# Stick-breaking stage: who makes the high and low parts of a head pair's result

## The diff under test

ScalarE copies the bank of pairs 0 to 4 to SBUF, into the queries' place QB, which also frees the bank for TensorE. GpSimd copies it from there to HH and subtracts HH from it into HL. The last pair, 5, goes as before. TensorE's wait before it overwrites a bank is now for ScalarE's copy instead of for HL; ScalarE and VectorE wait for GpSimd's work before the last pair, so that the counts of parts keep their order.

```diff
+            pool.wait_ge(sems["hl"], split_done("B.mix", 1))
+            for g in range(NT - 1):
+                pool.wait_ge(sems["sb_pair"], g + 1)
+                pool.tensor_copy(HH[:, g, :], QB[:, g, :]).then_inc(sems["hh"], 1)
+                pool.wait_ge(sems["hh"], split_done("B.mix", g + 2))
+                pool.tensor_tensor(HL[:, g, :], QB[:, g, :], HH[:, g, :].bitcast(F32), ALU.subtract).then_inc(sems["hl"], 1)
             load_keys(2)
...
                     if c == 0 and g >= 2:
-                        pe.wait_ge(sems["hl"], split_done("B.mix", g))
+                        pe.wait_ge(sems["sb_pair"], g - 1)
...
             def pair_out(g):
                 act.wait_ge(sems["sb_o"], 2 * g + 2)
-                A(HH[:, g, :], PS[:, SB_OUT[g % 2], :], ACT.Copy).then_inc(sems["hh"], 1)
+                if g < NT - 1:
+                    A(QB[:, g, :], PS[:, SB_OUT[g % 2], :], ACT.Copy).then_inc(sems["sb_pair"], 1)
+                else:
+                    act.wait_ge(sems["hh"], split_done("B.mix", NT))
+                    A(HH[:, g, :], PS[:, SB_OUT[g % 2], :], ACT.Copy).then_inc(sems["hh"], 1)
...
-                    if n % 2 == 1 and n >= 3:
-                        mix_lo("B.mix", g + 1, PS[:, SB_OUT[(g - 1) % 2], :], g - 1)
                     weights(n)
                 split_lo(R0["B.out"] + 1)
+                dve.wait_ge(sems["hl"], split_done("B.mix", NT))
                 mix_lo("B.mix", NT + 1, PS[:, SB_OUT[(NT - 1) % 2], :], NT - 1)
```

More of the change, by code:

```diff
@@ L111 @@
 out_ready ow par_in gains_in pool_mm pool_s pool_z qd rcnt_in rk rope_cos rope_done rope_in
-df_b rows_in rows_tr rq rs rsc rv sb_z sb_half sb_keep sb_beta sb_first sb_scan sb_w sb_t sb_at sb_o
+df_b rows_in rows_tr rq rs rsc rv sb_z sb_half sb_keep sb_beta sb_first sb_scan sb_w sb_t sb_at sb_o sb_pair
 lv_t sc_act sc_dve sc_k sc_ws spread sig silu sq sqa sqrt ss st tile t1 gated0 u_mm u_sb uh ul vn vr_mm xf zeroed vrow vtr w_sb
```

## The computation

```python
def stick_breaking_attention(q, k, v):
    ...
    for blk in range(S // SB_BLOCK):          # SB_BLOCK = 128
        ...
        z = jnp.einsum('bthd,bshd->bhts', q[:, t0:t1], kb) * scale
        before = s_idx < t_idx
        log_beta = jax.nn.log_sigmoid(z)
        log_1m_beta = jnp.where(before, jax.nn.log_sigmoid(-z), 0.0)
        tail = lax.cumsum(log_1m_beta, axis=3, reverse=True) - log_1m_beta
        a = jnp.where(before, jnp.exp(log_beta + tail), 0.0)
        outs.append(jnp.einsum('bhts,bshd->bthd', a.astype(vb.dtype), vb))
    return jnp.concatenate(outs, axis=1).reshape(B, S, H * Dh)
...
        y = jnp.concatenate([mix, cross], axis=-1) @ w_out[i]
```

## Baseline

| | before |
|---|---|
| time, median of 3 runs | 2056.13 us (2056.03 to 2057.82) |
| the profiled execution: its time, its span | 2056.67 us, 2054.8 us |
| busy over the span: TensorE, VectorE, ScalarE, GpSimd | 98%, 53%, 36%, 11% |
| shares of the chain that ended last: TensorE, VectorE, ScalarE | 91%, 5%, 2% |
| scans of KEEP (VectorE): first and last start | 866.7 us, 917.3 us |
| granted TensorE clock, mean | 0.997 of full speed |

### One profiled run, no edit

How to read it: one execution, slowest core, us unless ns; L and a number is a source line. 1 busy time by engine, 2 the same in 40 slices (tenths; PEclk the granted TensorE clock), 3 DMA queues, 4 the chain that set the end, 5 groups by cost and what they waited for, 6 DMA issues and landing times.

```text
span 2054.8 us, 27336 instructions
## 1 busy us (share of the span) xinstructions
PE 2018.2 (98%) x11013; PEld 1679.6 (82%) x11013; DVE 1096.8 (53%) x1411; ACT 737.8 (36%) x1043; POOL 227.6 (11%) x205
## 2 busy tenths in 40 slices
PE   8999999999999999989999999999999999999998
PEld 7887788888888888878888888888888778888886
DVE  4674775655354453493735445465775435444453
ACT  6444544422222242585412222332673432222221
POOL 4000222400000130003200000322102010000002
PEclk9999999999999999999999999999999999999999
DMA  6221002122222322103222222334222112222221
GB/s 256 82 102 62 23 23 79 66 103 102 102 82 101 123 83 84 60 2 123 82 103 103 85 99 102 107 130 143 83 76 110 62 62 93 92 102 102 92 91 62
DMA packets 28332, 186.91 MB, mean 91 GB/s; under 512 B 3536, under 2 KB 3664, under 8 KB 6480
## 3 DMA queue, kind: packets, MB, share of 16 engines
q1 hardware_dynamic: 25200, 173.48, 23.4%
q0 software_dynamic: 2320, 11.01, 1.6%
q10 hardware_dynamic: 720, 1.11, 0.2%
HBM read 181.39 MB, written 2.10 MB: 89 GB/s over the span
## 4 chain that ended last, share of the span: by engine, by line
PE 91%; DVE 5%; ACT 2%; DMA 1%; issue 1%; POOL 0%; ACTq 0%; DVEq 0%; SPq 0%; POOLq 0%
PE PS L596 89%; DVE Y L2291 1%; DVE KEEP L2675 1%; DMA STG<-weights 1%; DVE WL L2291 1%; DVE Y L2288 1%; ACT WH L1567 1%; DVE Y L2675 0%; DMA MX<-mem_t 0%; PE PS L823 0%; POOL SQA L480 0%; PE PS L625 0%; DVE HL L2291 0%; DVE SQ L2291 0%; ACT Y L1567 0%
## 5 line engine op out<-in xcount | busy, mean ns | idle before, releaser
L596 PE MATMUL PS<-HH,WH 128*128 128x512 f32 x1544 | 608.8, 394 | 1.0 <-DVE HL L2291 0.8
L596 PE MATMUL PS<-HH,WL 128*128 128x512 f32 x1544 | 602.2, 390 | 0.0
L596 PE MATMUL PS<-HL,WH 128*128 128x512 f32 x1544 | 591.7, 390 | 0.0
L1567 ACT ACTIVATE WH<-STG 128x2048 fp32r<-128x2048 f32 (+2 forms) x168 | 307.3, 1830 | 518.7 <-PE PS L596 516.5
L2291 DVE TENSOR_TENSOR WL<-STG,WH 128x2048 fp32r<-128x2048 f32 (+1 forms) x160 | 358.3, 2240 | 244.7 <-ACT WH L1567 244.5
L596 PEld LDWEIGHTS PS<-HH,WH 128*128 128x128 f32 x1544 | 290.3, 188 | 65.5 <-issue 5.0
L596 PEld LDWEIGHTS PS<-HH,WL 128*128 128x128 f32 x1544 | 290.4, 188 | 60.4
L596 PEld LDWEIGHTS PS<-HL,WH 128*128 128x128 f32 x1544 | 290.5, 188 | 59.7 <-issue 0.7
L596 PE MATMUL PS<-UPH,WH 128*128 128x512 f32 x832 | 324.4, 390 | 1.4 <-DVE UPL L2288 1.4
L596 PE MATMUL PS<-UPH,WL 128*128 128x512 f32 x832 | 324.0, 389 | 0.0
L596 PE MATMUL PS<-UPL,WH 128*128 128x512 f32 x832 | 323.9, 389 | 0.0
(11 more groups left out here) (319 smaller groups left out, 1991.8 us busy)
## 6 DMA issues: line engine op xcount, KB each, us to landing
STG<-weights SPq DMA_DIRECT2D x159, 1024.0 KB, 4.8
KEY_STG<-weights POOLq DMA_DIRECT2D x4, 1024.0 KB, 6.0
XT<-x_t SPq DMA_DIRECT2D x2, 1024.0 KB, 10.1
KEY_X<-mem_t POOLq DMA_DIRECT2D x2, 1024.0 KB, 5.2
out_t<-Y SPq DMA_DIRECT2D x8, 256.0 KB, 2.0
STG<-weights SPq DMA_DIRECT2D x4, 256.0 KB, 5.6
MX<-mem_t ACTq DMA_DIRECT2D x4, 256.0 KB, 7.6
CON<-consts SPq DMA_DIRECT2D x1, 1024.0 KB, 7.3
```

The source lines that it names most:

```text
L596: return pe.matmul(o, l, r, start=start, stop=stop, **kw)
L1567: return act.activation(o, i, f, **kw)
```

## Forecast, written ahead of the run

The prediction took VectorE to bound the stick-breaking stage: 2.6 us removed and 7.6 us added by GpSimd collisions give net +5.0 us on 2056.1 us, so 2061.1 us, range 2053.4 to 2064.5.

## Timing with the edit

About level: a run takes 0.2% more time than it did.

| | before | after |
|---|---|---|
| time, median of 19 runs each | 2056.98 us (2055.57 to 2059.98) | 2061.55 us (2059.52 to 2063.91) |
| ratio after / before, 95% interval | | 1.002, [1.0014, 1.0026] |
| profiled execution: time, span | 2056.67 us, 2054.8 us | 2060.35 us, 2058.6 us |
| busy: VectorE, GpSimd | 1096.8 us, 227.6 us | 1101.2 us, 242.1 us |

The kernel became slower by 0.2%; by the interval that is 2.9 to 5.4 us.

What follows compares the result with a forecast made beforehand.

Steps and rivals of the forecast that it cites:

- VectorE sets the pace of the stage: Stick-breaking stage: waits run through VectorE nearly without a break, about 9.3 us per pair; ScalarE and TensorE wait for it.
- Removed: 4 x 0.66 = 2.6 us: Stick-breaking stage: low-part subtraction HL leaves VectorE's chain, 0.66 us for each of pairs 0 to 3, 2.6 us saved.
- The fifth pair costs and gains nothing: Pair 4, stick-breaking stage: TensorE is already busy with the output products, so nothing was counted for it.
- Added: 4 x 1.9 = 7.6 us, the full length of GpSimd's two operations: Stick-breaking stage: VectorE waits about the length of GpSimd's copy (0.62 us) and subtraction (1.27 us), 7.6 us over four pairs.
- Net +5.0 us, 2061.1 us: Whole kernel: removed and added time together make it 5.0 us slower, from 2056.1 to 2061.1 us.
- The other side: GpSimd gets its turns in VectorE's gaps, 2053.2 us: Stick-breaking stage, rival: GpSimd runs in VectorE's gaps, saving four or five subtractions, about 2053.2 us; no separate chance given.
- That the scans might not collide: Stick-breaking stage, same rival's alternative: VectorE's scans do not collide with GpSimd, about 2053.2 us; no separate chance given.

## Review

### Why the prediction was right

The main cause of the slowdown: VectorE, which the stick-breaking stage waits for, loses 1.43 us per head pair to GpSimd's copy and subtraction, because they read SBUF while VectorE works on two SBUF operands (its two weight products of a step take 2.90 us in the chain of waits instead of 1.47); it saves only 0.60 us per pair by handing its own subtraction over. Shown three ways: the changed kernel with the reading operations replaced by one-column memsets took 2055.09 us, ratio 0.9987 to the kernel before; with over 2 us of pure writing per pair in their place 2055.04 us, ratio 0.9988; and the kernel before, with the same kind of reads added for no engine's use, 2061.82 us, ratio 1.0023.

Point by point:

- *VectorE sets the pace of the stage.* Held. With its subtraction gone and no GpSimd reads put in, a pair took 0.60 us less and the stage 40.34 us instead of 42.73; ScalarE and TensorE had room to follow.
- *Removed: 4 x 0.66 = 2.6 us.* Slightly too much: 2.39 us, four times 0.60, as the changed kernel without GpSimd's reads showed. The 0.66 us is the instruction's own length; in the timeline of the kernel before the next product starts 0.58 us after it (894.91 and 895.49), while it still runs.
- *The fifth pair costs and gains nothing.* Held. Its products beside GpSimd took 3.00 us instead of 1.55, but TensorE was in the output products by then: from the end of the stage (919.95 us before, 923.33 after) to 971.11 and 974.47 us the two chains stay 3.36 to 3.38 us apart.
- *Added: 4 x 1.9 = 7.6 us, the full length of GpSimd's two operations.* The mechanism was right and this term was too large. The stage took 46.09 us with GpSimd's reads and 40.35 us with GpSimd only writing, so it was 5.74 us, about 4 x 1.43. The copy was sized at 0.62 us from two copies on 64 partitions and cost VectorE 0.35 us; the subtraction, 1.27 us long, cost 1.07. That the 0.2 us missing of the subtraction is start-up which each engine gets done while it waits for the other is a guess: no run isolated it.
- *Net +5.0 us, 2061.1 us.* The stage gave +3.36 us in the profiled runs, the span +3.8 us, and the medians differ by 4.6 us, with an interval of 2.9 to 5.4. Of the span's 3.8 us, 0.46 are one TensorE piece at the very end (1.13 us instead of 0.67), which the kernel with GpSimd only writing shows as well (1.13 us), so it is not the collision. The mechanism gives the 3.36 us, 1.6 less than forecast; that the medians lie closer to +5.0 is luck as far as the traces tell. That 2061.1 came within 0.45 us of 2061.55 is luck too: the forecast change was 0.4 us too large, and the median forecast from, 2056.13 us, 0.85 us lower than the kernel before had in the larger set of runs, 2056.98.
- *The other side: GpSimd gets its turns in VectorE's gaps, 2053.2 us (just under the forecast range).* It did not, for there were none: from 890 to 915 us VectorE is recorded busy for 25.00 of the 25 us in the kernel before as in the one after. (The pieces called issue in the chain of waits are no idle time of VectorE: in the kernel after, it ran a scan from 894.32 to 894.98 us, through the piece from 894.45 to 894.90.) That the scans might not collide was wrong too: with the subtraction and the end of the copy among them, four took 4.38 us instead of 2.96.

The Trainium skill, page "SBUF — State Buffer", section "Who interferes with whom", says the same: a VectorE instruction with two SBUF inputs contends with a GpSimd instruction that reads SBUF, not with one that only writes it. This case's traces agree on each half: the two products took 2.97 us beside the copy and the subtraction, 1.54 us beside memsets (timeline). The Trainium skill adds there that a VectorE instruction with at most one SBUF input does not contend, if it is in none of the modes that use two ports; this case's trace agrees: the subtraction out of PSUM beside GpSimd's copy took 0.66 us, as without it.

### What to carry to other kernels

Work handed from VectorE to GpSimd can come back as waiting time where that work reads SBUF and VectorE is busy with instructions of two SBUF operands: compare the VectorE time saved (here 0.60 us per pair) with the length of the GpSimd reads that replace it (here about 1.9 us by the forecast's estimate, of which 1.43 came back). The instruction taken off VectorE here, with one operand in PSUM, did not collide with a GpSimd read (0.66 us beside the copy); in its place stand a copy and a subtraction that read SBUF, and these do. Look for the pattern in the timeline: instructions of both engines that are each longer than when alone and end in turn.

### What the runs showed of the hardware that was not expected

Who gets the next turn is not settled by who came first. With a copy and a subtraction per pair added on GpSimd to the kernel before, for no engine's use, GpSimd's subtraction was let in between the two products for the second and third pair (1.82 us), and for the others it waited through both products and more. The fourth had come no later than the third: for both, its record starts 0.02 us before the first product's (905.25 and 905.27, 915.59 and 915.61 us). GpSimd's rows of that timeline for the third, fourth and fifth pair (start us, length us; the last one met the last step's products and a 2.28 us subtraction on VectorE):

```profile
904.21 0.96 POOL L558 COPY QKB<-HH 128x512 f32<-128x512 f32 x1 [7.47 <-ACT HH L1573]
905.25 1.82 POOL L560 TENSOR_TENSOR QKB<-QKB,HH 128x512 f32<-128x512 f32 x1
914.55 0.96 POOL L558 COPY QKB<-HH 128x512 f32<-128x512 f32 x1 [7.47 <-ACT HH L1573]
915.59 3.77 POOL L560 TENSOR_TENSOR QKB<-QKB,HH 128x512 f32<-128x512 f32 x1
924.85 0.96 POOL L558 COPY QKB<-HH 128x512 f32<-128x512 f32 x1 [5.50 <-ACT HH L1573]
925.89 4.92 POOL L560 TENSOR_TENSOR QKB<-QKB,HH 128x512 f32<-128x512 f32 x1
```

The first and the fourth pair's subtractions (3.71 and 3.77 us) came in among the scans and cost them 3.99 - 2.96 = 1.03 us each, about what the products lost in the two pairs before (1.07); only the last (4.92 us), which waited to 930.8 us for VectorE to run out of such work, cost nothing. What decides the turn was not tried.
